# Conv taps of a hybrid trunk split between TensorE and VectorE, and an attention gate product moved to GpSimd

### What does this kernel compute?

```python
def depthwise_conv(x, w, b):            # k = 31, pad = 15, one filter per channel
    k = w.shape[0]
    pad = k // 2
    y = lax.conv_general_dilated(x, w[:, None, :], window_strides=(1,),
                                 padding=[(pad, k - 1 - pad)],
                                 dimension_numbers=('NWC', 'WIO', 'NWC'),
                                 feature_group_count=x.shape[-1])
    return y + b

def conformer_conv_mixer(h, w_in, b_in, w_dw, b_dw, ln_w, ln_b, w_out, b_out):
    v, g, z = jnp.split(h @ w_in + b_in, 3, axis=-1)
    u = v * jax.nn.sigmoid(g)
    u = depthwise_conv(u, w_dw, b_dw)
    u = jax.nn.silu(layer_norm(u, ln_w, ln_b))
    return (u * jax.nn.silu(z)) @ w_out + b_out

# attention: o = softmax(q k' * scale + bias) v for each head, then
#   y = (o * silu(z)) @ w_out
```

### What was edited?

Of the 31 taps, 13 (`DVE_TAPS`) leave TensorE. VectorE computes them as one chain of multiply-adds into a float32 tile, each reading its block of `uv` at the tap's shift; GpSimd adds that tile to the tile with the other 18 taps, and the result is stored from a DMA queue of GpSimd (the queue follows the engine that wrote the tile), where it was stored from ScalarE's. The loop that builds all 31 diagonals is unchanged. In the attention, the gate product `gt = oo * szt` goes from VectorE to GpSimd. The pool `t512` grows from 4 to 8 tiles, and `b512` shrinks from 16 to 8.

```diff
+DVE_TAPS = [1, 4, 7, 10, 13, 16, 19, 22, 25, 28, 30, 2, 14]
+POOL_TAPS = []
...
-        t512 = Rot(K.pool("t512", [128, TT], F32, 4))
+        t512 = Rot(K.pool("t512", [128, TT], F32, 8))
...
-        b512 = Rot(K.pool("b512", [128, TT], BF16, 16))
+        b512 = Rot(K.pool("b512", [128, TT], BF16, 8))
...
                         pt, pb = K.ps()
-                        for k in range(31):
-                            P.op('pe', 'matmul', 
-                                pt[:, 0:n], lhsT=dgv[:, k * 128:(k + 1) * 128], rhs=uv[:, k:k + n],
-                                start=(k == 0), stop=(k == 30), r=[dg_b, uu_b], w=[pb], inc=(k == 30))
+                        pe_taps = [k for k in range(31) if k not in DVE_TAPS and k not in POOL_TAPS]
+                        for ii, k in enumerate(pe_taps):
+                            P.op('pe', 'matmul', pt[:, 0:n], lhsT=dgv[:, k * 128:(k + 1) * 128], rhs=uv[:, k:k + n],
+                                 start=(ii == 0), stop=(ii == len(pe_taps) - 1), r=[dg_b, uu_b], w=[pb], inc=(ii == len(pe_taps) - 1))
+                        accd, accd_b = t512.next()
+                        for ii, k in enumerate(DVE_TAPS):
+                            wk = PV[:, m, r_wdw + k:r_wdw + k + 1]
+                            if ii == 0:
+                                P.op('dve', 'tensor_scalar', out=accd[:, 0:n], in0=uv[:, k:k + n], scalar1=wk, scalar2=None,
+                                     op0=ALU.mult, r=[uu_b, PV_b], w=[accd_b])
+                            else:
+                                P.op('dve', 'scalar_tensor_tensor', out=accd[:, 0:n], in0=uv[:, k:k + n], scalar=wk, in1=accd[:, 0:n],
+                                     op0=ALU.mult, op1=ALU.add, r=[uu_b, PV_b], w=[accd_b])
                         ct, ct_b = t512.next()
...
+                        accp, accp_b = t512.next()
+                        P.op('pool', 'tensor_tensor', out=accp[:, 0:n], in0=accd[:, 0:n], in1=ct[:, 0:n], op=ALU.add,
+                             r=[accd_b, ct_b], w=[accp_b])
+                        P.dma('auto', 'dma_start', out=C_d[m * 128:(m + 1) * 128, t0:t0 + n], in_=accp[:, 0:n], r=[accp_b], w=[C_b])
...
-                        P.op('dve', 'tensor_tensor', out=gt[R, 0:N], in0=oo[R, 0:N], in1=szt[R, 0:N], op=ALU.mult,
+                        P.op('pool', 'tensor_tensor', out=gt[R, 0:N], in0=oo[R, 0:N], in1=szt[R, 0:N], op=ALU.mult,
                              r=[oo_b, szt_b], w=[gt_b])
```

More of the change, by code:

```diff
@@ L536, in conv_layer @@
                         ct, ct_b = t512.next()
-                        P.op('act', 'activation', out=ct[:, 0:n], in_=pt[:, 0:n],
-                                                                              func=AF.Identity, bias=bdw, scale=1.0,
+                        P.op('act', 'activation', out=ct[:, 0:n], in_=pt[:, 0:n], func=AF.Identity, bias=bdw, scale=1.0,
                              r=[pb, PV_b], w=[ct_b])
-                        P.dma('auto', 'dma_start',
-                            out=C_d[m * 128:(m + 1) * 128, t0:t0 + n], in_=ct[:, 0:n], r=[ct_b], w=[C_b])
+                        accp, accp_b = t512.next()
```

### What does the profiler show before the change?

One profiled execution on the slowest core, in us unless ns is written; L12 is line 12 of the kernel. 1 busy time (PEld: TensorE's weight loads), 2 busy tenths in 40 slices (PEclk: granted clock), 3 DMA queues, 4 the chain that ended last, 5 costly groups with the idle time before them and its releaser, 6 DMA issues.

```text
span 9614.7 us, 122622 instructions; the slowest of 8 cores (9509.2 to 9614.7 us)
## 1 busy us (share of the span) xinstructions
PE 5431.3 (56%) x32960; PEld 3513.0 (37%) x32960; DVE 3392.8 (35%) x6587; ACT 2892.0 (30%) x6083; POOL 1525.4 (16%) x1408
## 2 busy tenths in 40 slices
PE   2656754578555555788556444454333556677444
PEld 2324643333343344534444222222111442266333
DVE  1221123322665666311111455566554121111333
ACT  0763012231332233223222222222223337710221
POOL 1000001000000000300000344455443110000110
PEclk5888877787555555789778666666666778888776
DMA  9222111244222222244222222222112213311101
GB/s 167 41 40 53 43 47 38 56 104 100 77 78 81 72 81 74 52 98 87 61 54 63 67 73 76 71 68 71 67 69 87 79 29 53 53 43 52 38 31 53
DMA packets 925471, 636.47 MB, mean 66 GB/s; under 512 B 321536, under 2 KB 884864, under 8 KB 912512
## 3 DMA queue, kind: packets, MB, share of 16 engines
q1 hardware_dynamic: 518208, 384.44, 13.3%
q0 software_dynamic: 181184, 107.76, 8.4%
q10 hardware_dynamic: 225408, 136.41, 4.6%
HBM read 512.25 MB, written 217.58 MB: 76 GB/s over the span
## 4 chain that ended last, share of the span: by engine, by line
PE 38%; DVE 18%; ACT 16%; issue 13%; DMA 9%; POOL 3%; ACTq 2%; DVEq 1%; SPq 0%; POOLq 0%
PE ps L183 38%; DVE t L183 6%; DVE arena L183 5%; ACT arena L183 5%; ACT L183 4%; DVE big L183 4%; DMA bigb<-XBC_d 3%; ACT big L183 2%; ACT t L183 2%; POOL arena L183 2%; DVE stat L183 2%; DMA arena<-ada_w 1%; ACT b L183 1%; ACT ptp L183 1%; POOL big L183 1%
## 5 line engine op out<-in xcount | busy, mean ns | idle before, releaser
L183 PE MATMUL ps<-arena 128*128 128x512 bf16 (+4 forms) x11712 | 2254.2, 340 | 1379.9 <-DVE arena L183 400.8
L183 PEld LDWEIGHTS ps<-arena 128*128 128x128 bf16 (+1 forms) x11712 | 1080.1, 106 | 2796.7 <-issue 2253.2
L183 PE MATMUL ps<-bigb,arena 128*128 128x256 bf16 x8928 | 1104.1, 288 | 773.9 <-DVE bigb L183 435.8
L183 PEld LDWEIGHTS ps<-bigb,arena 128*128 128x128 bf16 x8928 | 908.5, 103 | 961.7 <-issue 803.0
L183 PE MATMUL ps<-big,cst_sb 128*128 128x256 f32 x1728 | 566.5, 499 | 624.1 <-ACT big L183 607.1
L183 ACT ACT_TABLE_LOAD x497 | 637.7, 1283 | 658.7 <-PE ps L183 467.5
L183 PEld LDWEIGHTS ps<-big,cst_sb 128*128 128x128 f32 x1728 | 439.8, 261 | 742.8 <-issue 655.2
L183 PE MATMUL ps<-arena,cst_sb 128*128 128x512 f32 x768 | 581.8, 863 | 136.2 <-POOL arena L183 133.6
L183 POOL TENSOR_TENSOR X<-X,t 128x256 f32<-128x256 f32 x384 | 278.1, 724 | 2196.1 <-DVE t L183 2180.4
L183 POOL TENSOR_TENSOR arena<-t,cst_sb 128x512 f32<-128x512 f32 x384 | 460.2, 1212 | 542.1 <-PE ps L183 312.6
L183 ACT ACTIVATE ptp<-t 128x128 bf16<-128x128 f32 x1216 | 315.3, 306 | 724.2 <-DVE t L183 717.0
(11 more groups left out here) (85 smaller groups left out, 5762.1 us busy)
## 6 DMA issues: line engine op xcount, KB each, us to landing
big<-btab SPq DMA_DIRECT2D x192, 320.0 KB, 3.6
arena<-ada_w POOLq DMA_DIRECT2D x24, 1024.0 KB, 11.9
arena<-conv_w_in POOLq DMA_DIRECT2D x96, 256.0 KB, 6.1
C_d<-t ACTq DMA_DIRECT2D x192, 128.0 KB, 1.8
big<-C_d SPq DMA_DIRECT2D x24, 1024.0 KB, 6.5
bigb<-XT_d SPq DMA_DIRECT2D x48, 512.0 KB, 4.9
YF_d<-big SPq DMA_DIRECT2D x24, 1024.0 KB, 5.0
big<-YF_d SPq DMA_DIRECT2D x24, 1024.0 KB, 4.8
```

The source lines that it names most:

```text
L183: ins = getattr(eng, fn[0])(*fn[1], **fn[2])
```

### How fast was the old version?

| what | value |
|---|---|
| time, median of 2 runs | 9673.49 us (9658.95 to 9688.02) |
| the profiled execution, its own time | 9616.21 us |
| span of its slowest core (core 5) | 9614.7 us |
| spans of all cores | 9509.2 to 9614.7 us |
| PE (matmul) busy | 5431.3 us, 56% |
| DVE (VectorE) busy | 3392.8 us, 35% |
| ACT (ScalarE) busy | 2892.0 us, 30% |
| POOL (GpSimd) busy | 1525.4 us, 16% |

### What did the forecast say?

VectorE's chain of dependent multiply-adds was taken to bound the depthwise stage: 9673 us plus about 1000 for the two layers' depthwise stages minus 150 for the attention gives about 10,520 us, range 10,240 to 10,780.

### Faster or slower?

Run time went up by 8.5%.

| | before | after |
|---|---|---|
| median time | 9595.97 us (10 runs, 9542.83 to 9688.02) | 10408.59 us (11 runs, 10365.03 to 10521.2) |
| ratio, 95% interval | | 1.0851 [1.0817, 1.0884] |
| the profiled execution, its own time | 9616.21 us | 10475.62 us |
| span of its slowest core | 9614.7 us (core 5) | 10473.9 us (core 2) |
| TensorE (PE) busy | 5431.3 us | 5484.5 us |

The change makes the kernel 813 us (8.5%) slower. Some executions of either kernel show a lower granted clock on one die and take one to three per cent longer, so where few runs were made the lowest time is given beside the median.

What follows compares the result with a forecast made beforehand.

Steps and rivals of the forecast that it cites:

- The size of the chain: Depthwise stage, VectorE: thirteen dependent links of 0.59 us (0.48 plus 0.11 of wait), 7.7 us per block, 92 us per chunk.
- The memset behind the chain: Depthwise stage: in six blocks per chunk a memset behind the previous chain delays the load, 2.6 us each, 15 us per chunk.
- The stage: Depthwise chunk: 120 us against 57, 63 us more; times 8 chunks and two layers, about 1000 us more.
- TensorE's 18 us per chunk bring nothing: Depthwise stage: 13 taps off TensorE save about 18 us per chunk, no gain because VectorE's chain is longer.
- The attention's gain: Attention: gate product leaves VectorE's chain, up to 178 us; larger t512 loosens the scores; 150 us taken off.
- GpSimd's add hides behind the chain: Depthwise stage: GpSimd's add and store run hidden behind VectorE's chain and add no time to the sum.
- The starting time: Whole kernel: the time before the change, 9673 us, to which the forecast's terms were added.
- The strongest way to the other side: Depthwise stage: links near 0.25 us, chain 3.3 us, below TensorE's 3.5; kernel near 9,470 us; chance of faster 0.02.

### Why was the prediction right?

The prediction was 10,520 us with a range of 10,240 to 10,780; the kernel took 10,409 us. The main cause is that the depthwise stage became bound by VectorE: a chain of 13 instructions per block, of which each waits for the last, takes 7.4 to 7.7 us, where TensorE needed about 3.5 us for all 31 taps. With the taps alone put back on TensorE the kernel took 9488 us and not 10,409 (by the lowest runs 9363 and not 10,365), and its two depthwise stages took 445 and 467 us and not 936 and 956; with 6 taps on VectorE and not 13 it took 9659 us and the first of these stages 554.

- *The size of the chain* was forecast as 13 links of 0.59 us, 7.7 us: the 0.48 us of a tile of that size elsewhere in the kernel, plus 0.11 us of wait that the diagonals showed. The trace after has 0.58 us in a quiet stretch, and 7.69 us for a block. Right, with two small errors that cancel: the first of the 13 is a plain multiply and takes 0.46 us to the next, and GpSimd's add puts 0.36 us on a block. That the dependence is a real cost was tested: with two alternating sums, the same work came at 0.40 us a link where GpSimd was at rest, and the kernel took 10,042 us, 366 us less (411 us less by the two stages in the traces). The dependence costs rather 0.18 than 0.11 us, since links that don't wait for each other also overlap; this changed nothing in the sum, as all links were dependent.
- *The memset behind the chain* was forecast at 2.6 us for each of 96 blocks in the two layers, 250 us. In the trace it is 0.3 us of memset and 2.2 to 2.4 us of waiting for the load behind it. With memset and load put ahead of the chain the kernel took 10,184 us, 225 us less, and the two stages 196 us less, 2.0 us for each such block; the memset itself stays. Right.
- *The stage:* 63 us more per chunk and 1000 us in all were forecast; the stages grew by 490 and 489 us, 979 in all.
- *TensorE's 18 us per chunk bring nothing:* right, and more than that. Eighteen matmuls took 4.0 us in most blocks, 0.22 us each against 0.114 us before (42.45 us for 372), so that TensorE's busy time in the stage even rose from 336 to 351 us. It was hidden behind the chain.
- *The attention's gain* was put at 150 us, below the 178 us that the busy and idle time of the gate products added up to, with the larger pool said to help. The stage gained 174 us, so the term was 24 us too small. The larger pool does help, but little: with only the two pool sizes changed the attention blocks took 1438 to 1443 us on the eight cores, where the kernel before has 1452 to 1458 and the changed one 1276 to 1281, so some 15 us are the pools' and about 160 the gate product's. In the whole time they don't show (9615 against 9617 us, ratio 1.0001 [0.9938, 1.0065]).
- *GpSimd's add hides behind the chain:* nearly. It overlaps, but slows the chain beside it by 0.36 us in each of 96 blocks inside a sequence, some 35 us in all.
- *The starting time.* The sum started from 9673 us, the median of two runs; ten runs give 9596 us. The forecast of the difference, +847 us, stands against +813 measured. The 979 - 174 = 805 us of the stages account for it; the rest of the kernel moved by some tens of us either way from one trace to another, with unchanged code there, and isn't explained further.

The strongest way to the other side was links of 0.25 us, which would have kept the chain below TensorE's time. No link in any run came under 0.40 us, so it had no footing. With 0.40 us the chain would be 5.2 us and still the longer one.

What stays open: with six taps on VectorE the first depthwise stage still takes 554 us against 445 before, 109 us more. VectorE's waits for a load add up to 100 us in it, 46 of them; seven of these follow on the diagonals and had their like before the change, so by an estimate from these rows, at 2.2 us each, some 85 of the 109 us come from loads behind a memset. That was read and not tried. Nor was the store's move from ScalarE's queue to GpSimd's tried by itself; together with the rest of the split it lies within those 109 us.

### What carries over to other kernels?

Before work is moved off the engine that sets the pace, count the receiving engine's time for the same unit of work, with the cost of a dependent link and not only the busy time of one instruction: here 13 of 31 taps took twice as long on VectorE (7.4 to 7.7 us a block) as all 31 on TensorE (3.5 us). The saving on the old engine is void once the new one is longer, and every small instruction that stands in the new engine's program order, such as a memset that a load waits for, moves onto the path with it. Where a chain of sums on VectorE can't be avoided, two alternating accumulators shorten it, here a block from 7.69 to 5.81 us.

### What did the runs show of the hardware?

- *A multiply-add that waits for the one just before it costs VectorE 0.18 us more than one that waits for the last but one* (0.58 against 0.40 us for 128x256, where one is busy for 0.48 us in both). The Trainium skill, VectorE: DVE Perf Modes, section The DRAIN you can't avoid, says that a next instruction does not start until the one before has left the pipe, and that in its test of eight copies the semaphores between them cost nothing extra; it adds that one which is not held starts earlier. In these runs it counted what a link waits for: the number of instructions on VectorE stayed the same and each link still had a wait, but with the waits one link further back the links overlapped, one coming every 0.40 us, and the kernel fell by 366 us in spite of one more add on GpSimd.
- *Fewer matmuls did not make TensorE less busy.* At 31 a block the granted clock of the stage was 0.88 of 2.4 GHz and 31 matmuls came in about 3.5 us; at 25 it was 0.77; at 18, with TensorE idle for 3 to 6 us between blocks, it was 0.62, and 18 mostly took 4.00 us, 0.22 us each, the lower of the two levels, 1.2 and 2.4 GHz. Just behind 36 matmuls in a row 18 took 2.13 us, 0.118 us each, the upper level.
- *GpSimd beside VectorE's two-input instructions:* one add of 0.71 us lengthened the chain by 0.36 us, two adds (1.69 us) by 0.92 us. With the add beside the plain multiply, which reads one tile, that one took 0.67 us instead of 0.35.
